# Where six pairs of modulation units stand in the weight stream: in and behind the scans, or among the feed-forward's input units

**Profile.** The page is one execution under the profiler, slowest core; times in us unless marked ns, Lnnn a source line. Parts: engine busy times, 40 slices in busy tenths (PEclk is TensorE's granted clock), DMA queues, the critical chain, the costliest instruction groups (busy, mean ns, idle before and its releaser), DMA issues. The chain is left out here.

```text
span 2155.0 us, 48560 instructions
## 1 busy us (share of the span) xinstructions
PE 1982.0 (92%) x20924; PEld 1709.9 (79%) x20924; DVE 1263.9 (59%) x2165; ACT 932.8 (43%) x1166; POOL 31.4 (1%) x62
## 2 busy tenths in 40 slices
PE   8999999999999999999999999999989787777666
PEld 8998859989999989988689899999968664444333
DVE  5887869488678567896885687786525311111111
ACT  5554545574555454556455654664421211111011
POOL 0000000000000000000000000000000000000000
PEclk9999999999999999999999999999999999888897
DMA  6555333444445544653434444555676899999998
GB/s 232 179 204 186 132 143 139 167 169 173 176 178 189 208 160 160 221 202 141 157 124 151 178 149 183 177 185 191 255 299 245 340 415 422 422 421 422 422 422 332
DMA packets 71791, 499.43 MB, mean 232 GB/s; under 512 B 8416, under 2 KB 8544, under 8 KB 13264
## 3 DMA queue, kind: packets, MB, share of 16 engines
q1 hardware_dynamic: 66528, 480.75, 58.4%
q0 software_dynamic: 4528, 15.28, 2.1%
q10 hardware_dynamic: 576, 1.05, 0.2%
HBM read 495.90 MB, written 1.15 MB: 231 GB/s over the span
## 5 line engine op out<-in xcount | busy, mean ns | idle before, releaser
L2563 DVE TENSOR_TENSOR ring_r<-ring,weights_and_u_split 128x2048 fp32r<-128x2048 f32 x88 | 201.5, 2292 | 81.3 <-ACT weights_and_u_split L1932 77.7
L1015 PE MATMUL bank<-weights_and_u_split,ring_r 128*128 128x256 f32 x1880 | 246.4, 283 | 0.0
L1015 PEld LDWEIGHTS bank<-weights_and_u_split,ring_r 128*128 128x128 f32 x1880 | 234.8, 192 | 0.0
L1010 PE MATMUL bank<-weights_and_u_split,hidden_and_weights_high 128*128 128x256 f32 x1664 | 211.5, 285 | 0.0
L1560 PE MATMUL bank<-arena 128*32 128x256 f32 x1552 | 130.4, 471 | 85.0 <-DMA arena<-stream 81.8
L1010 PEld LDWEIGHTS bank<-weights_and_u_split,hidden_and_weights_high 128*128 128x128 f32 x1664 | 203.6, 192 | 5.0 <-issue 4.3
L1932 ACT ACTIVATE weights_and_u_split<-ring 128x2048 fp32r<-128x2048 f32 x88 | 167.6, 1907 | 60.6 <-PE bank L1015 42.0
L2920 DVE COPY arena<-bank 128x128 f32<-128x128 f32 x32 | 9.3, 292 | 286.6 <-PE bank L1578 286.6
L1560 PEld LDWEIGHTS bank<-arena 128*32 128x32 f32 x1552 | 55.6, 127 | 152.6 <-issue 119.2
L2563 DVE TENSOR_TENSOR ring_r<-ring,hidden_and_weights_high 128x2048 fp32r<-128x2048 f32 x64 | 146.2, 2287 | 33.9 <-ACT hidden_and_weights_high L1932 33.8
L2098 ACT ACTIVATE arena<-bank 64x256 f32<-64x256 f32 x32 | 12.1, 377 | 340.6 <-PE bank L1560 340.6
(11 more groups left out here) (470 smaller groups left out, 3595.9 us busy)
## 6 DMA issues: line engine op xcount, KB each, us to landing
ring<-stream SPq DMA_DIRECT2D x323, 1024.0 KB, 4.9
arena<-stream SPq DMA_DIRECT2D x127, 1024.0 KB, 26.1
arena<-rows_scratch POOLq DMA_DIRECT2D x48, 256.0 KB, 4.0
place_of_rows<-stream SPq DMA_DIRECT2D x2, 1024.0 KB, 6.5
place_of_parameters<-stream SPq DMA_DIRECT2D x2, 1024.0 KB, 8.0
u<-stream SPq DMA_DIRECT2D x2, 1024.0 KB, 10.9
h<-x_d ACTq DMA_DIRECT2D x4, 256.0 KB, 5.2
out<-arena SPq DMA_DIRECT2D x2, 512.0 KB, 3.1
```

The source lines that it names most:

```text
L1010: pe.matmul(bank[:, c * S:(c + 1) * S], whi[k][:, c * P:(c + 1) * P], yhi[k] if xx is None else xx[:, k, :], start=(sub == 0 and c == part ...
L1015: mm = pe.matmul(bank[:, c * S:(c + 1) * S], wlo[k][:, c * P:(c + 1) * P], yhi[k] if xhi is None else xhi[:, k, :], start=False, stop=(end ...
L2563: tt(scan_high_or_low(k, ring_r[:, POS[k] % RING, :]), scan_high_or_low(k, w), high(k).bitcast(F32), ALU.subtract)\
```

**Starting point.**

- time, three runs: 2153.75, 2158.98, 2159.10 us; median 2158.98
- profiled execution: 2157.01 us, span 2155.0 us
- busy share of the span: TensorE matmul 92%, VectorE 59%, ScalarE 43%
- TensorE clock granted, whole span: 0.966
- ring loads, weight stream: 323 of 1 MB, 4.9 us from issue to landing (median)
- first layer, from to: second scan about 280 to 420 us, third about 420 to 500, input units of the feed-forward about 570 to 696

**Computes.**

```python
for l in range(DEPTH):                       # first block, 2 layers
    ...                                      # input projections, SSD, HGRN2 and mLSTM scans
    ...                                      # branch products, x = x + merged @ w_out
    h = _rmsnorm(x, norm_ffn_g[l])
    up = _dwconv(h @ w_up[l], ffn_conv_w[l], ffn_conv_b[l])      # 22 units of 256 columns
    ...                                      # gated hidden, @ w_down, ple gate
for l in range(DEPTH_2):                     # second block, 1 layer
    mod = jax.nn.silu(c) @ w_ada[l] + b_ada[l]                   # [1, 1024] @ [1024, 6144]
    sh1, sc1, g1, sh2, sc2, g2 = jnp.split(mod, 6, axis=-1)
    ...                                      # attention and pooling, routed experts
```

**Change tried.** The six pairs (three per layer) leave their places behind the first `mv` unit (second scan), behind the third `gh` unit (third scan) and behind the last `bh` unit. They stand behind the feed-forward's input units 3, 9 and 15. Within `sched`, a pair's products come right after the input unit, ScalarE's copy at the end of the same step, and the column turns after the next input unit. The buffers of the copied rows move to three that are free there. The arithmetic and the bytes stay.

```diff
--- before.py
+++ after.py
@@ -54,22 +54,20 @@
 ADA1 = len(KINDS)
 KINDS = KINDS + ["ada"] * (2 * PAIRS1)
 UNITS = len(KINDS)
+ADA_AFTER = (3, 9, 15)
 
 def unit_order():
 
-    out, bh, o = [], OF["bh"], OF["out"]
+    out, o = [], OF["out"]
     ple = OF["ple"]
     for n in range(ADA1):
         if n != ple:
             out.append(n)
-        if n == OF["mv"]:
-            out += [ADA1, ADA1 + 1]
-        elif n == OF["gh"] + 2:
-            out += [ADA1 + 2, ADA1 + 3]
-        elif n == bh + 3:
-            out += [ADA1 + 4, ADA1 + 5]
-        elif n == o + 3:
+        if n == o + 3:
             out.append(ple)
+        elif n - OF["up"] in ADA_AFTER:
+            first = ADA1 + 2 * ADA_AFTER.index(n - OF["up"])
+            out += [first, first + 1]
     return out
 
 
@@ -335,7 +333,7 @@
         HIDE, UAGAIN, ROW = (0, 4), 8, 128
         ADA, ROPE = (60, 62), 104
         LOGITS, ROUTE, MEMBER, WROUTE = 124, 125, 127, 128
-        ADA_L = (66, 96, 16)
+        ADA_L = (90, 92, 94)
         UTOK, XE, SGE, HSE, HTE, YE, PICKS, GAIN, WNOW = 0, 8, 10, 11, 12, 13, 129, 128, (14, 15)
         ONCE_AT = {2: 64, 3: 72, 4: 80, 5: 88, 6: 96}
         E_AT = {0: 32, 1: 40, 2: 48, 3: 56, 4: 24, 8: 16, 9: 104, 10: 112}
@@ -664,10 +662,6 @@
             k = i - HG_DELAY
             if 0 <= k < HSTEPS:
                 sched.append(("hgA", k))
-            if i == 8:
-                sched += [("ada", 0), ("ada_read", 0)]
-            elif i == 9:
-                sched.append(("ada_cols", 0))
             if k == 1:
                 sched.append(("ssd_root", 0))
             if 0 <= k - 1 < HSTEPS:
@@ -703,10 +697,6 @@
         for i in range(1, 10):
             if i >= 2:
                 sched += [("split", MID[i]), ("unit", gh + i)] if i < 8 else [("products", bh + i - 8)]
-            if i == 2:
-                sched += [("ada", 1), ("ada_read", 1)]
-            elif i == 3:
-                sched.append(("ada_cols", 1))
             if i == 8:
                 sched.append(("mlvar", 0))
             if i == 9:
@@ -727,19 +717,25 @@
                 sched.append(("mlscale", 0))
         sched += [("hi", bh + 3), ("xhi", (3, range(2))), ("mlcentre", 1), ("mlprime", 0), ("products", bh + 2), ("read", bh + 1),
                   ("mlvar", 1), ("lo", bh + 3), ("mlscale", 1), ("xlo", (3, range(2))), ("products", bh + 3), ("split", bm),
-                  ("ada", 2), ("ada_read", 2), ("read", bh + 2), ("mlturn", 1), ("xsplit", (3, range(2, 4))), ("read", bh + 3),
+                  ("read", bh + 2), ("mlturn", 1), ("xsplit", (3, range(2, 4))), ("read", bh + 3),
                   ("split", bm + 1)]
-        sched += [("split", bm + 2), ("unit", bm), ("ada_cols", 2), ("split", bm + 3), ("unit", bm + 1), ("split", out_), ("unit", bm + 2),
+        sched += [("split", bm + 2), ("unit", bm), ("split", bm + 3), ("unit", bm + 1), ("split", out_), ("unit", bm + 2),
                   ("xsplit", (4, range(3))), ("split", out_ + 1), ("unit", bm + 3), ("xsplit", (4, range(3, 4))), ("split", out_ + 2)]
         sched += [("unit", out_), ("split", out_ + 3), ("unit", out_ + 1), ("square", 0), ("unit", out_ + 2),
                   ("square", 1), ("square", 2), ("sq_add", 0), ("hi", up), ("unit", out_ + 3), ("lo", up), ("square", 3), ("norm", 1), ("parts", 1), ("split", up + 1), ("unit", OF["ple"])]
         for i in range(24):
             if i < 22:
                 sched += [("split", up + i + 2), ("unit", up + i)]
+            if i in ADA_AFTER:
+                sched.append(("ada", ADA_AFTER.index(i)))
+            elif i - 1 in ADA_AFTER:
+                sched.append(("ada_cols", ADA_AFTER.index(i - 1)))
             if 1 <= i < 23:
                 sched.append(("hid", i - 1))
             if i >= 2:
                 sched.append(("hsplit", i - 2))
+            if i in ADA_AFTER:
+                sched.append(("ada_read", ADA_AFTER.index(i)))
         down, pleg = OF["down"], OF["pleg"]
         tail = list(range(down, down + 12)) + list(range(pleg, pleg + 4))
         for at, n in enumerate(tail):
```

**Estimate beforehand.** TensorE never pauses in the input units, so moved work is paid in full there and only partly regained from the scans. 14 + 16 - 12 = 18 us slower, 2177, shaded to 2175 us; range 2160 to 2189.

**After the run.** Change in run time: +1.2%.

The changed kernel takes 2182.4 us (median of four runs, 2178.42 to 2185.48) against 2158.3 us (median of four): ratio 1.0115, 95% interval 1.009 to 1.014. It is 24 us slower, in the predicted range. The profiled executions lie further apart, at spans of 2183.6 and 2155.0 us.

A forecast was written before the change was run, and what follows sets the result against it.

The forecast's parts named there:

- The mechanism: Behind each pair among the input units, late slot load delays the bank's last read: free after 11.2 us, needed at 7.7.
- Up to 3.5 us per pair: TensorE's longest stand behind each pair, with a landing of 4.9 us; 1.6 us with a landing of 3 us.
- the 2.7 us that the sum then took: Stall per pair behind the pairs in the input units, as put into the sum: 16 us for six pairs.
- 14 us of moved work: Six pairs moved into the input units, each 1.93 us of products and about 0.4 us of column turns, paid in full.
- 16 us of stalls: TensorE's new wait behind the six pairs among the input units, taken at 2.7 us each.
- 12 us back from the scans: Return from the scans and the stretch before the output units: scan steps wait for VectorE, splits wait less for the ring.
- took for covered: In the input units, the delay behind a pair also covers the same lack of the next unit.
- its strongest rival: Early load keeps stall near 1 us, scans return 20 us or more: 2155 us, not slower; no separate chance given.

**Why the prediction was right.**

**The main cause.** The kernel is 24 us slower because a pair among the input units makes TensorE stop behind it, and then run at half clock. Two things together do it. The pair takes two of the four ring slots, so the unit behind it is loaded into a slot that only just came free, and ScalarE, which takes its list in order, waits for that load before it reads the bank that the unit of that slot has filled; and the pair takes one of three banks, so that just this bank is wanted one turn earlier. In the changed kernel this made TensorE stand for 21.5 us and cost 12.4 us more at the lower clock. With ScalarE and VectorE set to read that bank ahead of the split, and nothing else changed, the time was 2157.7 us, equal to the kernel before (2157.1 in the same comparison, ratio 0.9998); with only the pair moved to a fourth bank it was 2162.7 us. Either one removes these stops, so neither the late load nor the bank alone would have made them.

**What was forecast right.** The mechanism. The prediction followed one unit by durations: landing 4.9 us, high half of the weights 1.9, low half 2.3, VectorE's last read of the bank 1.65, so that the bank comes free 11.2 us after its unit ends, while TensorE wants it at 7.7. Measured at the first pair: the unit ended near 575.9 us, the last read of its bank at 586.87, so 11.0 us later, and TensorE stood for 3.37 us; behind the six pairs it stood for 3.25 to 3.50. "Up to 3.5 us per pair" was the right size, and the 2.7 us that the sum then took was not. The Trainium skill, page "PSUM — Partial Sum Buffer", section "Engine vs sequencer instructions", has the queues of ScalarE and VectorE as strictly first in, first out; this case's trace agrees, with ScalarE idle for 8.01 us before a split while, for the last 5.2, a filled bank stood behind it in its list. The Trainium skill, page "DMA: Bandwidth & Descriptors", section "Anatomy of one DMA — SWDGE (gpsimd) path", gives, for loads that GpSimd issues, about 2 us plus the bytes over 436 kB per us, an estimate of 4.4 us for a unit of 1 MB; the trace has 4.9 us for these loads, which SyncE issues.

**What each term measured.** The prediction was 14 us of moved work, 16 us of stalls, 12 us back from the scans: 18 us. In the profiled executions the feed-forwards of the two layers grew by 49.9 us together:

- The pair's own work: 2.66 us and not 2.3. It was read where little else disturbs: with the pairs in a fourth bank, two of them start at 581.85 and 620.39, with six units of 5.76 us and a pause of 1.32 us between. Six pairs make 16.0 us.
- The stops: 21.5 us, not 16. Six of 3.25 to 3.50 us make 19.9, where 2.7 each was taken; and there were seven, since once the unit after the next also stopped, for 1.55 us, which the prediction took for covered.
- The clock: not in the prediction at all. What is left of the 49.9 us, 12.4 us, is TensorE at 1.2 GHz in 30.7 us of stretches behind the pauses. Pauses were measured as the cause, and not the pairs' narrow products: with each pair's products done twice the pauses shrank to 1.5 to 1.9 us, the lower clock was gone, and the kernel took 2175.7 us against 2182.4, less with more work. The Trainium skill, page "TensorE: Matmul & The Clock Gate", section "What's actually happening", says that the gate's ratio follows how busy TensorE has been recently; the trace agrees so far that five of the six pauses of 3.3 to 3.5 us were followed at once by a granted clock near 0.5, and the sixth after one more pause of 1.55 us.
- The stretches that lost the pairs gave back 22.2 us, not 12. This was the worst-sized term. I priced it at a little less than the pairs' own 14 us, since TensorE has pauses there, and missed that the pairs made some of these pauses. The prediction named this as half of its strongest rival, 20 us or more given back; that half came true, and the other half, a stop near 1 us, did not.

The kernel before, third scan, around its pair (timeline):

```profile
427.17 1.91 ACT L1932 ACTIVATE weights_and_u_split<-ring 128x2048 fp32r<-128x2048 f32 x1 [2.86 <-DMA ring<-stream]
...
429.59 1.93 PE L1028 MATMUL bank<-ring,mod 128*32 128x256 f32 x32
...
434.76 1.92 ACT L1932 ACTIVATE hidden_low<-ring 128x2048 fp32r<-128x2048 f32 x1 [5.19 <-DMA ring<-stream]
...
441.43 1.13 PE L1228 MATMUL banks_by_token<-arena 128*128 128x256 f32 x4 [1.39 <-DVE arena L2503]
...
443.56 0.91 PE L1239 MATMUL banks_by_token<-arena 128*128 128x129 f32 x6 [1.00 <-DVE arena L2524]
```

ScalarE waits for loads behind the pair, the scan's steps that stand behind the split in its list come late, and TensorE stands for 1.39 and 1.00 us. The same steps in the changed kernel, without these waits:

```profile
432.90 1.03 PE L1224 MATMUL banks_by_token<-arena 128*128 128x256 f32 x4
433.76 0.83 PE L1235 MATMUL banks_by_token<-arena 128*128 128x129 f32 x6
```

That the loads behind the pair are the reason is read from these rows; no run tested it alone. Compared by the starts of the same instructions, the three pairs of the first layer cost 4.6, 5.3 and 1.6 us where they stood. The first of them shows both sides: its products were free, because the scan step behind it started at 284.11 us with them and at 284.06 us without; but later TensorE stood for 2.63 us in front of the step at 295.31 us, and the clock fell. A pair thus cost 3.8 us on average (11.4 of three) in the old places and 8.3 us (49.9 of six) among the input units.

The difference is 49.9 less 22.2, and 1.0 in everything behind the second feed-forward: 28.6 us in these two executions, and 24 us in the timed medians. The forecast of 2175 us came out 7 us low, because one missed term (the clock, 12) and two undersized ones (stops and pair's work, 7.5) outweighed the undersized return (10). That it lies so near was in part luck: the two largest errors, the clock left out and the return too small, nearly cancel.

**Not settled.** Which pauses the lower clock follows: it came at once after five of the six of 3.3 to 3.5 us, and it came after one of 2.62 us, one of 1.70 us and one of 1.55 us, but not after the six of 1.52 to 1.85 us of the kernel with each pair's products done twice. So the length of a pause does not decide alone. How much of the 22.2 us each pair's waits in its old place explain was read by comparing starts in the first layer only. How a pair would do with its two units apart in the stream was not tried.

**What to carry to other kernels.**

Before you put work into a stage where one engine never pauses, count what it takes besides time: here two of four ring slots and one of three banks. Follow one unit through every engine's list in order, from the slot that comes free to the bank that is wanted next, with durations from the rows; that gave 3.5 us for a stop that measured 3.25 to 3.50. In a list that an engine takes in order, put the read that frees a buffer ahead of the step that waits for a load; here that took the time from 2182.4 to 2157.7 us. Price the old place by the same walk, since work that seems to fill pauses may be making them.

**What the hardware did that I had not expected.**

A pause of 3.3 us of TensorE cost 3.3 us and then about 2 us more: 12.4 us over six pairs, in stretches at a granted clock of about 0.5. Therefore even useless work in the pause was worth something: with the products of all six pairs done twice, 10 us more of TensorE's work, the pauses were 11.5 us shorter, the lower clock was gone, and the feed-forwards were 13.7 us shorter (2175.7 against 2182.4 us by the medians).
